# An encoder layer on four working cores of eight: the mixer's late values move into the used masks' place, a buffer is lent twice, and TensorE spreads the weights of the norms

### Which function is being tuned?

```python
mixed = concat(windowed_gqa(...), gla_mixer(...), rglru_mixer(...)) @ w_out   # inputs: rmsnorm(x, g) @ w_in
x = x + rmsnorm(mixed, norm_mix_post)
h = rmsnorm(x, norm_x_pre); memn = rmsnorm(mem, norm_mem)                     # 256 memory tokens
x = x + rmsnorm(cross_attention(h, memn, xq, xk, xv, xo), norm_x_post)        # 4 heads of 512
h = rmsnorm(x, norm_ff_pre)
x = x + rmsnorm(square(relu(h @ w_up)) @ w_down, norm_ff_post)                # hidden 8192
```

### Which lines change?

- The mixer's queries, gates and values (`q_a`, `gate_b`, `cy`, `v_a`, `mix_a`) move from the areas `la` and `la_e` to `late`, where masks lay that are used up once `pair_ready` is set; what writes them first now waits for that. `la`'s part of `gla_area` becomes one more buffer (`TMP_LENT`) from slot 30 up to `xk` 2.
- The weights of the three norms arrive as four rows of 512 each, instead of as [128 x 1024] tiles. TensorE spreads them over the partitions (`spread_gain`, four products of 64 x 512), and ScalarE copies the result from PSUM to `yg`, which VectorE then multiplies in place.
- The memory is laid out in two halves of columns, so that each half is one of `lru_area`'s buffers. The contexts of the second pair of heads run two, then four `xv` slots, then two. The first of the lent buffers is free from slot `xv` 8 and the sixth context on, the second from `xv` 12 and the eighth context.

```diff
-SPANS += [(CTX_LENT, S_AK + 2, FIRST["xv"])] + [(b, S_AK + 2, len(SLOTS)) for b in GLA_FREED]
-SPANS += [(b, FIRST["xv"], len(SLOTS)) for b in (*H_LENT, TMP_LENT)] + [(b, FIRST["xv"] + 9, len(SLOTS)) for b in LRU_LENT]
+SPANS += [(TMP_LENT, S_AK + 2, FIRST["xk"] + 2), (CTX_LENT, S_AK + 2, FIRST["xv"])] + [(b, S_AK + 2, len(SLOTS)) for b in GLA_FREED]
+SPANS += [(b, FIRST["xv"], len(SLOTS)) for b in (*H_LENT, TMP_LENT)] + [(b, FIRST["xv"] + HALF * CPB + after, len(SLOTS)) for b, after in zip(LRU_LENT, (0, 4))]
...
-        mem_in = lru_area[:, 0:MT * D].rearrange("p (m d) -> p m d", m=MT)
+
+        mem_in = lru_area[:, 0:MT * D].rearrange("p (c m d) -> p c m d", c=HALF, m=MT)
...
-        q_a, gate_b, cy = (la.rearrange("p t s n -> p (t s n)")[:, at:at + n * TOK].rearrange("p (h n) -> p h n", h=n)
+        q_a, gate_b, cy = (late[:, at:at + n * TOK].rearrange("p (h n) -> p h n", h=n)
                            for at, n in ((0, A_HEADS), (A_HEADS * TOK, 4), ((A_HEADS + 4) * TOK, 4)))
...
-        v_a = la_e.rearrange("p t s n -> p (t s n)")[:, B_HEADS * B_VAL:].rearrange("p (t n) -> p t n", t=TT)
+        v_a = late[:, (A_HEADS + 8) * TOK:3 * NB].rearrange("p (t n) -> p t n", t=TT)
+        assert 3 * NB <= N_MASKS
...
-        mix_a = la_e.rearrange("p t s n -> p (t s n)")[:, 0:A_HEADS * TOK].rearrange("p (h n) -> p h n", h=A_HEADS)
+        mix_a = q_a
...
-        mem_junk = gla_area[:, 0:D]
+        mem_junk = gla_area[:, 4 * KPS * NB:4 * KPS * NB + D].rearrange("p (c d) -> p c d", c=HALF)
+
+        def mem_chunk(m, kc):
+            return mem_in[:, kc // UNIT, m, kc % UNIT * P:(kc % UNIT + 1) * P]
...
-        wz_flat = part(EARLY, early, "wz")
-        post_gain = [[late[:, 0:NB], late[:, NB:2 * NB]], [late[:, 2 * NB:3 * NB], wz_flat], [late[:, 0:NB], late[:, NB:2 * NB]]]
-        assert 3 * NB <= N_MASKS and wz_flat.shape[1] == NB
+
+        gain_rows = [part(EARLY, early, "wz")[32 * k:32 * k + 2 * HALF, :] for k in range(3)]
...
+        GAIN_BANK = (4, 0, 2)
+        gain_ps = [[ps[:, GAIN_BANK[k] + b, :] for b in range(HALF)] for k in range(3)]
...
-                if b in (CTX_LENT, *GLA_FREED) and s < FIRST["xq"]:
+                if b in LRU_LENT and s > FIRST["xv"]:
+
+                    sp.wait_ge(x_ctx, 6 + 2 * LRU_LENT.index(b))
+                if b in (TMP_LENT, CTX_LENT, *GLA_FREED) and s < FIRST["xk"]:
                     sp.wait_ge(o_mm, 1)
...
-            pool.wait_ge(pair_ready, 1)
-            pool.dma_start(late[:, 0:HALF * NB], t["post_gain"][0]).then_inc(gain_landed, 16)
-            for b in range(HALF):
-                pool.dma_start(post_gain[1][b], t["post_gain"][1][:, b * NB:(b + 1) * NB]).then_inc(gain_landed, 16)
+            pool.wait_ge(z_mm, 1)
+            for k in range(3):
+                pool.dma_start(gain_rows[k], t["post_gain"][k]).then_inc(gain_landed, 16)
...
             pool.wait_ge(slots_used, after_slot(LAST_LENT_SLOT))
-            pool.dma_start(mem_in, t["mem"].rearrange("(m p) d -> p m d", p=P)).then_inc(mem_landed, 16)
-            pool.wait_ge(x_added, HALF)
-            pool.dma_start(late[:, 0:HALF * NB], t["post_gain"][2]).then_inc(gain_landed, 16)
+            pool.dma_start(lru_area[:, 0:MT * D], t["mem"]).then_inc(mem_landed, 16)
...
+
+            def spread_gain(k):
+
+                pe.wait_ge(gain_landed, 16 * 3)
+                for b in range(HALF):
+                    for c in range(HALF):
+                        row = 32 * k + HALF * b + c
+                        one_of = ident[32 * k:32 * k + 2 * HALF, row:row + 1].to_broadcast([2 * HALF, TOK])
+                        mm = pe.matmul(gain_ps[k][b][c * TOK:(c + 1) * TOK], one_of, gain_rows[k], start=True, stop=True, tile_position=(32 * k, c * TOK))
+                mm.then_inc(gain_formed, 1)
...
-            mixed(range(8, 16))
+            mixed(range(8, 15))
+            spread_gain(0)
+            mixed(range(15, 16))
...
-                        mm = pe.transpose(mT_ps[i][:, c, m * P:(m + 1) * P], mem_in[:, m, kc * P:(kc + 1) * P], ident)
+                        mm = pe.transpose(mT_ps[i][:, c, m * P:(m + 1) * P], mem_chunk(m, kc), ident)
...
-                        mm = pe.matmul(ctx_ps[b][:, i, :], mem_in[:, m, kc * P:(kc + 1) * P], x_pT[:, g, m, :], start=(m == 0), stop=(m == MT - 1))
+                        mm = pe.matmul(ctx_ps[b][:, i, :], mem_chunk(m, kc), x_pT[:, g, m, :], start=(m == 0), stop=(m == MT - 1))
...
-            for b in range(4):
-                context(1, b)
+            context(1, 0)
+            context(1, 1)
             turn(U_XV)
-            values_of(1, range(0, 8))
+            values_of(1, range(0, 4))
+            context(1, 2)
+            context(1, 3)
+            values_of(1, range(4, 8))
             pe.wait_ge(ctx_ready, 8)
             for kc in range(KC):
                 if kc % UNIT == 0:
...
+                if kc == KC - 2:
+                    spread_gain(1)
...
             down_pairs(UPS - 1, 0)
             down_pairs(UPS - 2, 1)
+            spread_gain(2)
             down_pairs(UPS - 1, 1)
...
             def sublayer_out(k):
+
+                act.wait_ge(gain_formed, k + 1)
+                nc.scalar.copy(yg.rearrange("p b n -> p (b n)"), ps[:, GAIN_BANK[k]:GAIN_BANK[k] + HALF, :].rearrange("p b n -> p (b n)")).then_inc(gain_ready, 1)
                 for b in range(HALF):
...
             act.wait_ge(unit_turned, U_CB + 1)
+
+            act.wait_ge(pair_ready, 1)
             nc.scalar.activation(gate_b, turned(U_CB)[:, :, 1, :], ACT.Silu).then_inc(bg_ready, 1)
             nc.scalar.activation(cy, turned(U_CB)[:, :, 0, :], ACT.Gelu_apprx_tanh).then_inc(cy_ready, 1)
...
-                own(nc.scalar.activation(mem_junk, mem_in[:, m, :], ACT.Square, accum_out=m_ss[:, m:m + 1]))
+                own(nc.scalar.activation(mem_junk, mem_in[:, :, m, :], ACT.Square, accum_out=m_ss[:, m:m + 1]))
...
             def sublayer_out(k):
-                dve.wait_ge(gain_landed, 16 * (4 if k == 2 else 3))
+                dve.wait_ge(gain_ready, k + 1)
                 for b in range(HALF):
                     dve.wait_ge(y_squared, HALF * k + b + 1)
-                    ins = nc.vector.tensor_tensor(yg[:, b, :], y_ps[k][b], post_gain[k][b], ALU.mult)
+                    ins = nc.vector.tensor_tensor(yg[:, b, :], y_ps[k][b], yg[:, b, :], ALU.mult)
...
-            dve.wait_ge(unit_turned, U_AQ + 1)
-            nc.vector.tensor_copy(chunks(q_a, 0), turned(U_AQ)[:, :, :, ::-1]).then_inc(qa_ready, 1)
             dve.wait_ge(pair_mm, 1)
             for hd in range(B_HEADS):
                 ins = nc.vector.tensor_tensor(at_lv[OWN1:P, hd].rearrange("p e n -> p (e n)"), pair_ps[:, hd, :], pair_m, ALU.mult)
             own(ins)
             nc.vector.reduce_sum(at_own[OWN1:P], at_lv[OWN1:P].rearrange("p h e n -> p h n e"), AX_X).then_inc(pair_ready, 1)
+
+            dve.wait_ge(pair_ready, 1)
+            dve.wait_ge(unit_turned, U_AQ + 1)
+            nc.vector.tensor_copy(chunks(q_a, 0), turned(U_AQ)[:, :, :, ::-1]).then_inc(qa_ready, 1)
...
-            for b in range(4):
-                take_context(1, b)
             for u in range(HALF):
-                dve.wait_ge(unit_turned, U_XV + u + 1)
-                nc.vector.tensor_copy(chunks(o_x, u), turned(U_XV + u)).then_inc(ox_ready, 1)
+                take_context(1, HALF * u)
+                take_context(1, HALF * u + 1)
+                if u == 0:
+                    dve.wait_ge(unit_turned, U_XV + 1)
+                    nc.vector.tensor_copy(chunks(o_x, 0), turned(U_XV)).then_inc(ox_ready, 1)
+            dve.wait_ge(unit_turned, U_XV + 2)
+            nc.vector.tensor_copy(chunks(o_x, 1), turned(U_XV + 1)).then_inc(ox_ready, 1)
             sublayer_out(1)
...
-    shared["mem"] = np.ascontiguousarray(a["mem"][0])
-    gains = [rows_of(np.tile(a[name][0], (TOK, 1))) for name in ("norm_mix_post", "norm_x_post", "norm_ff_post")]
-    shared["post_gain"] = np.ascontiguousarray(np.stack(gains).reshape(3, P, -1))
+    shared["mem"] = np.ascontiguousarray(a["mem"][0].reshape(MT, P, HALF, -1).transpose(1, 2, 0, 3).reshape(P, -1))
+    gains = [a[name][0].reshape(HALF * HALF, NB) for name in ("norm_mix_post", "norm_x_post", "norm_ff_post")]
+    shared["post_gain"] = np.ascontiguousarray(np.stack(gains))
...
```

More of the change, by code:

```diff
@@ L367, in build_program @@
             "y_squared", "y_tot", "y_sd", "x_added", "x_turned", "h_ready", "n_squared", "n_tot", "n_sd", "rs_n_ready"))
+        gain_formed, gain_ready = sem("gain_formed"), sem("gain_ready")
         awake = sem("awake")
```

### What does the profiler show before the change?

The page is one execution under the profiler, slowest core; times in us unless marked ns, Lnnn a source line. Parts: engine busy times, 40 slices in busy tenths (PEclk is TensorE's granted clock), DMA queues, the critical chain, the costliest instruction groups (busy, mean ns, idle before and its releaser), DMA issues.

```text
span 659.9 us, 6411 instructions; the slowest of 8 cores (603.6 to 660.0 us)
## 1 busy us (share of the span) xinstructions
PE 594.3 (90%) x2822; PEld 275.1 (42%) x2822; DVE 109.9 (17%) x194; ACT 90.5 (14%) x153; POOL 6.0 (1%) x16
## 2 busy tenths in 40 slices
PE   8999999999998999999998999998778687777865
PEld 6778344588433334475533333332122222222222
DVE  5382736301303001121100100000000000000001
ACT  2115545111306021100001100000000000000000
POOL 0010000000000000000000000000000000000000
PEclk9999999999999999999999799999999999999999
DMA  7999992998799999999999999999999999999993
GB/s 313 423 420 374 421 421 104 422 419 312 276 399 420 422 421 421 420 420 421 417 406 429 428 427 428 428 428 427 429 427 428 427 429 428 429 427 427 428 424 134
DMA packets 28155, 262.36 MB, mean 398 GB/s; under 512 B 3160, under 2 KB 3168, under 8 KB 5088
## 3 DMA queue, kind: packets, MB, share of 16 engines
q1 hardware_dynamic: 27072, 257.23, 93.5%
q0 software_dynamic: 1056, 4.73, 1.8%
HBM read 261.41 MB, written 0.53 MB: 397 GB/s over the span
## 4 chain that ended last, share of the span: by engine, by line
PE 67%; DMA 28%; another core or an unknown queue 2%; ACT 2%; DVE 0%; issue 0%; POOLq 0%; DVEq 0%; POOL 0%
PE ps L538 28%; DMA ring<-in_doubles 21%; PE ps L547 11%; DMA h_all<-in_doubles 7%; PE ps L581 4%; PE ps L648 4%; PE ps L847 2%; PE ps L830 2%; PE ps L711 2%; PE ps L634 2%; PE ps L713 2%; PE ps L560 1%; PE ps L641 1%; PE ps L781 1%; PE ps L622 1%
## 5 line engine op out<-in xcount | busy, mean ns | idle before, releaser
L547 PE MATMUL ps<-ring,gla_area 128*64 128x512 f32 x440 | 99.1, 596 | 13.3 <-DMA ring<-in_doubles 9.7
L538 PE MATMUL ps<-ring,h 128*64 128x512 f32 x400 | 92.8, 607 | 13.9 <-DMA ring<-in_doubles 13.7
L538 PE MATMUL ps<-ring,gla_area 128*64 128x512 f32 x272 | 61.9, 597 | 6.1 <-DMA ring<-in_doubles 5.4
L547 PEld LDWEIGHTS ps<-ring,gla_area 128*64 128x64 f32 x440 | 30.8, 137 | 75.2 <-issue 53.7
L538 PEld LDWEIGHTS ps<-ring,h 128*64 128x64 f32 x400 | 28.7, 139 | 72.5 <-issue 61.3
L1425 DVE TENSOR_SCALAR stage<-ps,stat 128x512 f32<-128x512 f32 x8 | 6.0, 750 | 241.7 <-PE ps L538 241.7
L1137 ACT ACTIVATE gla_area<-ps 128x512 f32<-128x512 f32 x8 | 4.8, 598 | 253.3 <-PE ps L560 253.3
L538 PEld LDWEIGHTS ps<-ring,gla_area 128*64 128x64 f32 x272 | 19.1, 136 | 41.3 <-issue 36.2
L538 PE MATMUL ps<-gla_area,h 128*64 128x512 f32 x128 | 29.1, 596 | 4.9 <-DMA gla_area<-in_doubles 4.9
L538 PE MATMUL ps<-ring,h_all 128*64 128x512 f32 x128 | 28.1, 595 | 0.0
L648 PE MATMUL ps<-ring,h_all 128*128 128x512 f32 x64 | 27.8, 592 | 0.0
(11 more groups left out here) (243 smaller groups left out, 518.7 us busy)
## 6 DMA issues: line engine op xcount, KB each, us to landing
ring<-in_doubles SPq DMA_DIRECT2D x40, 2048.0 KB, 47.9
ring<-in_w_in SPq DMA_DIRECT2D x31, 1024.0 KB, 13.5
gla_area<-in_doubles SPq DMA_DIRECT2D x12, 2048.0 KB, 46.7
ring<-in_xv SPq DMA_DIRECT2D x13, 1024.0 KB, 20.7
ring<-in_w_out SPq DMA_DIRECT2D x12, 1024.0 KB, 13.7
ring<-in_xq SPq DMA_DIRECT2D x12, 1024.0 KB, 11.2
ring<-in_xk SPq DMA_DIRECT2D x12, 1024.0 KB, 18.7
h_all<-in_doubles SPq DMA_DIRECT2D x6, 2048.0 KB, 44.2
```

Of the source, the lines that this page charges most:

```text
L538: mm = pe.matmul(ps[c * TOK:(c + 1) * TOK, bank, :], rows(kk), slot(s)[:, HALF * kk + c, :], start=start and kk == 0, stop=stop and kk == ...
L547: mm = pe.matmul(ps[c * TOK:(c + 1) * TOK, Y_BANK[k] + b, :], rows, slot(s)[:, HALF * b + c, :], start=start, stop=stop, tile_position=(0, ...
```

### How long did it take before?

| | before |
|---|---|
| median of 3 runs | 660.61 us (660.02 to 661.94) |
| the profiled execution's own time | 661.92 us |
| its span on the slowest core | 660.0 us |
| TensorE busy | 594.3 us (90%) |
| VectorE, ScalarE busy | 109.9 us, 90.5 us |
| moved by DMA | 262.36 MB, mean 398 GB/s |
| of that by GpSimd's queue | 4.73 MB |
| chain of waits, shares of the span | TensorE 67%, DMA 28% |

### What did the forecast say?

The end is set by when the `w_up` and `w_down` stream starts, which hangs on TensorE. Terms 1.74 + 1.74 + 0.3, less about 0.3 of the old lull, give +3.5 us: 664.1 us, range 661.2 to 666.4.

### What happened to the run time?

The edit cost 0.82% of the run time.

| | before | after |
|---|---|---|
| median | 660.68 us (660.02 to 661.94, 4 runs) | 666.49 us (665.52 to 667.69, 4 runs) |
| ratio to before | | 1.0082, 95% interval 1.0068 to 1.0096 |
| span of the slowest core | 660.0 us | 665.5 us |
| TensorE busy | 594.3 us | 599.7 us |
| ScalarE busy | 90.5 us | 93.5 us |

The change makes the kernel slower by 0.8%, some 5.4 us by the ratio. It moves 1.55 MB less, as meant, and gives TensorE 5.4 us more work.

A forecast was written before the change was run, and what follows sets the result against it.

The forecast's parts named there:

- TensorE and the DMA take turns, and a lead in the DMA is given back before the turn: TensorE busy about 120 to 410 us, then waiting for DMA; earlier DMA lead only makes it run dry earlier before 330 us.
- The first double waits for one slot more, 1.74 us: At the first double, issued at 330.07 us: waits for 96 slots instead of 95, 1.74 us later.
- The second costs perhaps 0.3 us: At the next double after the first: waits for two slots more, perhaps 0.3 us.
- the old lull: DMA lull at 320 us, closed by splitting the contexts; about 0.3 us taken off the sum.
- The first spreading costs one slot, 1.74 us: First `spread_gain`, ahead of the first double: four products of 512 columns on busy TensorE, as much as one slot, 1.74 us.
- The split of the contexts has no cost on TensorE: Around 320 us: splitting the contexts closes the DMA's lull; no term given for TensorE's time.
- The second and third spreading are hidden: Second comes when the DMA is far ahead, third in TensorE's idle time; both hidden, no cost.
- The rival named in the prediction, that the lead of 2.5 MB is kept up to the end: Stream runs dry less deeply, keeps its lead; up to 5.9 us less, 655 us; faster by over 0.3% given 0.10.

### Why the prediction had the direction and the mechanism right, and was 2 us short

**The main cause.** The change delays the moment at which the DMA can begin to stream the feed-forward weights, and the kernel is bound by that stream from there to the end. These come as doubles, fetches of two slots (2 MB); a slot is 1 MB of weights, and a fetch waits until TensorE has finished a certain count of slots. In the kernel before, the first double was issued at 330.07 us and the second at about 333.5; after, at 334.17 and 340.06, with the DMA at 59 GB/s from 330 to 335 us. Between 325 and 350 us it moved 2.47 MB less than before, worth 5.8 us at the 427 GB/s of the stream; a lead of some 0.6 MB (1.4 us) was left to set against that, and at the end the stream stopped some 4.4 us later (from 645 to 650 us it ran at 418 GB/s against 147, from 650 to 655 us at 111 against 5). TensorE began its last 7.1 us of products at 652.30 us instead of 646.72. Two things did this. The placement makes these two fetches wait for 96 and 99 slots finished by TensorE, not 95 and 97: those two waits alone, put into the kernel before, made it 0.41% slower, and taking the extra buffer out of the kernel after, which restores 95 and 97, made that 0.39% faster. And TensorE spreads the weights of the three norms, first ahead of those counts: with those weights taken as one, so that nothing is spread, the kernel after was 0.41% faster. With both taken away the ratio to the kernel before was 1.0005 (0.9994 to 1.0016).

**TensorE and the DMA take turns, and a lead in the DMA is given back before the turn: right.** Taking the norm weights' 1.57 MB out of the kernel before changed its time by a ratio of 1.0000. In the kernel after, the lead that fewer bytes and one more buffer gave was lost at two places. The first was not foreseen: between 290 and 295 us the DMA moved at 152 GB/s instead of 419, since the next `xo` slots go to buffers that are released by the second product of scores, at 291.75 us. The kernel before has the same 10 us without an issue, up to 289.71 us, but was less far ahead and had enough fetches in its queue to bridge them. The second is the standstill at 330 us.

**The first double waits for one slot more, 1.74 us: right. The second costs perhaps 0.3 us: this step missed.** The two later waits alone, put into the kernel before, cost 2.7 us by the ratio, where the prediction's terms for them (1.74 + 0.3, less 0.3 for the old lull) gave 1.74. The queue was empty when the first double was issued. So the second was needed 4.9 us later, the time of 2 MB, and came after 5.9 us; the stream dipped again, to 328 GB/s at 340 to 345 us, where before it ran at 423. So the second wait costs about 1.0 us in place of 0.3. Nor did closing the old lull at 320 us give back the 0.3 us that was taken off for it: with the contexts split, but neither of the two causes, the kernel was no faster than before (ratio 1.0005).

**The first spreading costs one slot, 1.74 us: right in kind, a little small.** The end of the mixer's last slot moved by 2.04 us. Eight instructions (four products and their loads) took 1.86, and the slot behind them took 1.89 us in place of 1.74; elsewhere too a slot behind other work takes more (1.87 us at 167.69 us).

**The split of the contexts has no cost on TensorE: missed, by 0.35 us.** The change runs two of four `context` products, then four `xv` slots, then the rest. The prediction gave this no term for TensorE and counted only its effect on the lull. TensorE reached the end of the `xv` slots 2.38 us late, 2.04 of them from the spreading. The rest is again such restarts: two times 7.02 us for four slots in place of 13.88 for eight, and two times 3.77 in place of 7.34. This is read from the trace; on the kernel's time no run shows it apart from the noise.

**The second and third spreading are hidden: right for the second as far as the trace shows, wrong for the third.** The second stands at 360.6 us, where TensorE waits for no fetch and the DMA goes on at 428 GB/s. The third stands where TensorE waits 1.3 us for data, as the kernel without the spreadings shows, and takes 1.86; some 0.5 us come on top, directly before the end.

**The sum.** Predicted 3.5 us. The runs and rows give 2.7 (the two waits), 2.04 (first spreading), 0.35 (split contexts) and 0.5 (third spreading), in all 5.6; measured 5.4 by the ratio, which lies at the very top of the range that was stated (661.2 to 666.4 us). What the predicted sum lacked is the second wait (1.0 in place of 0.3), a little of the first spreading, the split, the third spreading, and the 0.3 that was taken off. The rival named in the prediction, that the lead of 2.5 MB is kept up to the end, fell: no run with fewer bytes was faster than the kernel before.

**Why more buffers made it slower.** Every fetch of 2 MB needs two neighbouring buffers that are both free, and the rule takes the pair that is free first. By the rule, the extra buffer shifts the ring by one buffer, from slot 50 on, so that the later half of the first double's pair is freed one slot later. The pair that took the second double before would now be free at 101 slots only, so the second goes to the lent pair of `h_all`, free at 99. With the old order of the contexts and the old spans of `lru_area`'s buffers, the same extra buffer gave waits for 93 and 96 slots, the stream ran at 419 GB/s through 330 to 335 us, and the kernel took 662.63 us, spreading included. So it is the alignment that costs, and nothing shows a cost of the buffer itself.

### What carries over to other kernels?

Where a kernel passes from a stage bound by an engine to one bound by the DMA, look for the last point at which the DMA runs dry ahead of the passage: in these runs only what happened to that point (the release it waits for, the engine's work ahead of it) moved the end, and bytes saved earlier were given back. Before a change of buffers, write down for the first few transfers of the DMA-bound stage which count each waits for, before and after; the one slot by which the first came later was worth its full time here (1.74 us), and with double transfers an extra buffer can make it later. New work on an engine counts by the stage in which it stands, and "in idle time" should be checked against the length of each idle stretch (1.3 us here, for 1.86 us of work).

### What did the runs show of the hardware?

The products that spread the weights sum over four partitions instead of 128 and are hardly cheaper for it. This is their line in the trace after, and a line of products over 128 partitions with the same 64 and 512 columns:

```profile
L753 PE MATMUL ps<-early,late x24: 587/587/638, 198.9 to 651.7; 4*64 4x512 f32 x24
...
L545 PE MATMUL ps<-ring,h_all x128: 592/592/643, 64.8 to 102.3; 128*64 128x512 f32 x128
```

The medians are 587 and 592 ns. Four of the small products with their loads took 1.86 us in a row, where the four of a slot take 1.74 us in a run of slots and 1.87 to 1.89 us behind other work.
